# Rewriting later weights as bf16 in DRAM, and other orders of work at three seams of a transformer layer

## What was changed

It has four parts. (1) During the projections GpSimd's queue copies w_rg, w_ga, w_gb, w_proj_ret, w_out, w_proj_na and the first half of w_up from float32 to bf16 scratch in DRAM, 23 steps, one in every seventh slot from slot 34; the later loads into SBUF read those copies, those of w_up from SyncE's queue. (2) In a slot with two pairs the group is split in two halves of four matmuls, with the first PV product and the next scores between them; VectorE and ScalarE follow that order. (3) At the start, w1 blocks are issued as w_ada arrives, four x tiles get places of their own and early loads, the bias table is loaded later, and the first groups are in another order. (4) The first FFN unit runs in the last step of stage 3, and the drain of the last tiles is woven with units 1 to 4.

```diff
+    wx_d = dscr("wx", [11, 128, 4096], BF16)
+    wu_d = dscr("wu0", [6, 2, 128, 2048], BF16)
...
-        for j in range(4):
-            w.wait_ge(wa_ld[j], 16)
-        for cb in W1_ORDER:
+        for i_, cb in enumerate(W1_ORDER):
+            w.wait_ge(wa_ld[min(i_ + 1, 3)], 16)
             w.e.dma_start(out=w1[:, :, cb * 512:(cb + 1) * 512],
...
-    groups = groups_of(8)
-    for n_ in range(8):
+    groups = (groups_of(8)[0:4] + [("v", 8, 32), ("v", 8, 33)] + groups_of(0)[0:8]
+              + [(kind, 8, t) for t in (32, 33) for kind in ("rk", "r0", "r1")] + [("v", 0, t) for t in range(4)]
+              + [(kind, 0, t) for t in range(4) for kind in ("rq", "rk", "r0", "r1")])
+    for n_ in range(1, 8):
         groups += groups_of(n_)
...
+    def xsrc(m):
...
+        if m == 2:
+            return qring[:, 1, :, :].rearrange("p a n -> p (a n)").bitcast(F32)
+        if m == 3:
+            return T_all[:, 0:2, :].rearrange("p a n -> p (a n)")
+        if m == 4:
+            return PT_all[:, :, :].rearrange("p a n -> p (a n)").bitcast(F32)
+        if m == 5:
+            return Sf[:, :]
+        return xt_all[:, m % 2, :]
...
+            if s in pair2_at:
+                if s < NS:
+                    pe1_group(w, s, range(0, 4))
+                pe1_PV(w, pair_at[s])
+                if s + 1 in pair_at:
+                    pe1_S(w, pair_at[s + 1])
+                if s < NS:
+                    pe1_group(w, s, range(4, 8))
+            elif s < NS:
+                pe1_group(w, s, range(8))
...
+    def pool1_cv(w, i):
+        if i < 10:
+            src, c0 = WX[i]
+            w.e.dma_start(out=wx(i), in_=src[:, c0:c0 + 512].rearrange("(k p) n -> p k n", p=128)
+                          ).then_inc(cv_ok[0 if i < 4 else 1].sem, 16)
...
+            w.e.dma_start(out=wu(n, part), in_=w_up_d[:, c0:c0 + wu_cols(n)].rearrange("(k p) n -> p k n", p=128)
+                          ).then_inc(cv_ok[2].sem, 16)
+
+    cv_at = {34 + 7 * i: i for i in range(23)}
...
+            if j == 32:
+                pe5_unit(w, 0)
+            if d and j < 32:
                 pe3_tx(w, j - 3)
...
     def pe35(w):
-        pe5_unit(w, 0)
+        pe5_unit(w, 1)
         pe3_tm(w, 31)
-        pe5_unit(w, 1)
+        pe3_tx(w, 29)
+        pe5_unit(w, 2)
         pe3_wo(w, 31, 0)
         pe3_wo(w, 31, 1)
         pe3_tx(w, 30)
-        pe5_unit(w, 2)
         pe5_unit(w, 3)
+        pe5_unit(w, 4)
         pe3_tx(w, 31)
```

More of the change, by code:

```diff
@@ L336, in build @@
     w1_ld = slots("w1_ld", 7)
+    cv_ok = [w1_ld[i].after(16) for i in range(3)]
     S1 = sems("btab_ld ones_set a_ss g_ms1 g_rs1 a_xn p_xt v_hx p_ip a_ip v_ip g_qk p_qt a_qT "
@@ L354, in build @@
               "g_ms g_rstd a_xn2 p_tx v_h2")
-    A_ld = [x_ld[i].after(16 * 17) for i in range(2)]
+    A_ld = [x_ld[i].after(16 * 15) for i in range(2)]
     H_ld = [hx_st[i].after(16 * (5 if i == 0 else 4)) for i in range(2)]
-    B_ld = slots("B_ld", 2)
+    xs_ld = slots("xs_ld", 4)
+    B_ld = [xs_ld[i].after(16) for i in range(2)]
     N_ld = [wr_ld[i].after(16 * (46 if i < 1 else 45)) for i in range(3)]
-    xt3_ld = slots("xt3_ld", 2)
+    xt3_ld = [xs_ld[2 + i].after(16) for i in range(2)]
     x1_st = slots("x1_st", 2)
@@ L380, in sp0 @@
                           ).then_inc(wa_ld[j].sem, 16)
-    W1_ORDER = (1, 2, 4, 5, 6, 0, 3)
+            if j >= 2:
+                sp1_x(w, 2 * j - 2)
+                sp1_x(w, 2 * j - 1)
+    W1_ORDER = (1, 2, 0, 4, 5, 6, 3)
     def pool0(w):
@@ L494, in build @@
         n_, i_ = divmod(m - 2, 4)
-        x_at[3 * i_ if n_ == 0 else slot0(n_ - 1) + 7 * i_ + 4] = m
+        x_at[(0, 2, 4, 5)[i_] if n_ == 0 else (22, 27, 32, 37)[i_] if n_ == 1 else slot0(n_ - 1) + 7 * i_ + 4] = m
     for t in range(32):
-        q_at[slot0(t // 4) + ((14, 20, 27, 29) if t < 28 else (16, 20, 24, 28))[t % 4]] = t
+        q_at[slot0(t // 4) + ((17, 21, 25, 29) if t < 4 else (14, 20, 27, 29) if t < 28 else (16, 20, 24, 28))[t % 4]] = t
     for s_, qt in list(end_of_qt.items()) + list(end2_of_qt.items()):
@@ L511, in piece_slot @@
     def piece_slot(i):
-        return 14 + i * 8 // 5
+        return 18 + i * 4 // 3
     piece_at = {}
@@ L523, in build @@
     for k in range(35):
-        s0_ = 12 + 2 * k if k < 4 else ip_at["r1", (k - 4) // 4, k - 4] + 2
+        s0_ = 20 + 2 * k if k < 4 else ip_at["r1", (k - 4) // 4, k - 4] + 2
         for half in range(2):
@@ L555, in sp1_x @@
         src = x_d[t * 128:(t + 1) * 128, :] if t < 32 else ctx_d[(t - 32) * 128:(t - 31) * 128, :]
+        if 2 <= m < 6:
+            w.e.dma_start(out=xsrc(m), in_=src).then_inc(xs_ld[m - 2].sem, 16)
+            return
         w.wait_ge(S1["a_xn"], m - 1)
-        w.e.dma_start(out=xt_all[:, m % 2, :], in_=src).then_inc(x_ld[m % 2].sem, 16)
+        w.e.dma_start(out=xsrc(m), in_=src).then_inc(x_ld[m % 2].sem, 16)
     def sp1_piece(w, i):
@@ L629, in sp1_sf, with sp1_btab @@
             w.e.dma_start(out=sf_d[k - 3, :, :], in_=Sfb[:, :]).then_inc(S1["sf_st"].sem, 16)
+    def sp1_btab(w):
+        w.wait_ge(S0["ada_pe"], 4)
+        w.e.dma_start(out=btab[:, :, :, :].rearrange("p e h q -> p (e h q)"), in_=rpbg_d[:, :]).then_inc(S1["btab_ld"].sem, 16)
     def sp1(w):
@@ L633, in sp1 @@
             sp1_rope(w, t)
[L634 to L639, removed]
         sp1_hx(w, 1)
@@ L644, in sp1 @@
             m = x_at.get(s + 1)
-            if m is not None and m + 1 < 34:
-                sp1_x(w, m + 1)
+            if m is not None and 6 <= m + 2 < 34:
+                sp1_x(w, m + 2)
+            if s == 6:
+                sp1_btab(w)
             kind, n, t = groups[s - 2] if 2 <= s < NS + 2 else (None, 0, 0)
@@ L657, in sp1 @@
                 sp1_hx(w, m)
+            if s == 10:
+                for i in range(3):
+                    sp1_piece(w, i)
             for i in piece_at.get(s, ()):
@@ L673, in act1_sq @@
     def act1_sq(w, m):
-        w.wait_ge(x_ld[m % 2], 16 * (m // 2 + 1))
+        if 2 <= m < 6:
+            w.wait_ge(xs_ld[m - 2], 16)
+        else:
+            w.wait_ge(x_ld[m % 2], 16 * (m // 2 + 1 if m < 2 else m // 2 - 1))
         w.wait_ge(S1["p_xt"], m - 1)
-        w.e.activation(xn_all[:, m % 2, :], xt_all[:, m % 2, :], AF.Square, accum_out=ssA[:, m:m + 1]
+        w.e.activation(xn_all[:, m % 2, :], xsrc(m), AF.Square, accum_out=ssA[:, m:m + 1]
                        ).then_inc(S1["a_ss"].sem, 1)
@@ L680, in act1_xn @@
         w.wait_ge(S1["g_rs1"], m + 1)
-        w.e.activation(xn_all[:, m % 2, :], xt_all[:, m % 2, :], AF.Copy, scale=rsA[:, m:m + 1]
+        w.e.activation(xn_all[:, m % 2, :], xsrc(m), AF.Copy, scale=rsA[:, m:m + 1]
                        ).then_inc(S1["a_xn"].sem, 1)
@@ L747, in act1 @@
                 act1_P(w, after_main(s))
+            if s in pair2_at and s + 1 in pair_at:
+                act1_P(w, pair_at[s + 1])
             if s < NS:
@@ L759, in act1 @@
                 act1_sq(w, x_at[s + 4])
-            if s in pair2_at and s + 1 in pair_at:
-                act1_P(w, pair_at[s + 1])
         for h in range(4):
@@ L784, in pe1_free, with pe1_group @@
                 w.wait_ge(S1["v_d"], i + 1)
-    def pe1_group(w, s):
+    def pe1_group(w, s, kos):
         kind, n, t = groups[s]
@@ L791, in pe1_group @@
         c0 = {"q": 0, "k": 512, "v": 1024, "rq": 1536, "rk": 2048, "r0": 2560, "r1": 3072}[kind]
-        w.wait_ge(w1_ld[c0 // 512], 16)
-        w.wait_ge(S1["v_hx"], 2 if n == 8 else 4 * n + 6)
-        pe1_free(w, ("g", s))
+        if 0 in kos:
+            w.wait_ge(w1_ld[c0 // 512], 16)
+            w.wait_ge(S1["v_hx"], 2 if n == 8 else 4 * n + 6)
+            pe1_free(w, ("g", s))
         if kind in ("k", "q"):
@@ L797, in pe1_group @@
             c0 += t * 128
-            for ko in range(8):
+            for ko in kos:
                 i = w.e.matmul(pb[:, 0:ntok], w1[:, ko, c0:c0 + 128], hx[:, ko, 0:ntok], start=(ko == 0), stop=(ko == 7))
@@ L801, in pe1_group @@
             i_ = t % 4
-            for ko in range(8):
+            for ko in kos:
                 i = w.e.matmul(pb[:, :], hx[:, ko, i_ * 128:(i_ + 1) * 128], w1[:, ko, c0:c0 + 512],
                                start=(ko == 0), stop=(ko == 7))
-        i.then_inc(S1["p_ip"].sem, 1)
+        if 7 in kos:
+            i.then_inc(S1["p_ip"].sem, 1)
     def pe1_xT(w, m):
@@ L896, in pe1 @@
                 pe1_S(w, after_main(s))
-            if s < NS:
-                pe1_group(w, s)
+            if s in pair2_at:
[8 more added lines that the diff above has]
+                pe1_group(w, s, range(8))
             if s in x_at:
@@ L908, in pe1 @@
                 pe1_d(w, d_at[s])
-            if s in pair_at:
+            if s in pair2_at:
+                pe1_PV(w, pair2_at[s])
+            elif s in pair_at:
                 pe1_PV(w, pair_at[s])
[L911 to L914, removed]
     def dve1_hx(w, m, k0, k1):
@@ L922, in dve1_hx @@
             n = 8 if B == 2 else B - 3
```

(135 more changed lines are left out.)

## The computation

```python
hx = modulate(rmsnorm(x), sh1, sc1); hc = modulate(rmsnorm(ctx), csh1, csc1)  # from silu(c) @ w_ada
q, k, v, rq, rk, rv, rg, ga, gb = split(hx @ w_in)     # widths 3x512, 2x512, 1024, 1024, 1024, 1024
o_na  = neighbourhood_attention(q, k, v, ctx k, ctx v, bias)   # 8 heads, window 8 x 16 and all context keys
o_ret = groupnorm(retention(rope(rq), rope(rk), rv) in both directions) * silu(rg)   # 4 heads
x = x + g1 * ((sigmoid(ga) * (o_na @ w_proj_na) + sigmoid(gb) * (o_ret @ w_proj_ret)) @ w_out)
u = conv3(modulate(rmsnorm(x), sh2, sc2) @ w_up)       # width 2 x 2816, depthwise over tokens
x = x + g2 * ((silu(u_a) * u_v) @ w_down)
y = rmsnorm(x) * final_norm_g
```

## The kernel as it stood

| | before |
|---|---|
| time, median of 3 (lowest to highest) | 2501.22 us (2498.94 to 2502.97) |
| profiled execution | 2504.71 us, span of its slowest core 2503.1 us |
| span of the eight cores | 2484.6 to 2503.1 us, granted clock 0.981 to 0.986 |
| TensorE busy | 2347.8 us (94%) |
| VectorE, ScalarE, GpSimd busy | 1425.0, 1230.9, 1113.6 us |
| DMA queue 1 (SyncE) | 188326 packets, 257.56 MB |
| DMA queue 0 (GpSimd) | 43120 packets, 36.18 MB |
| chain that ended last | PE 81%, DMA 6%, DVE 5%, ACT 3%, issue 3% |

### One profiled run, no edit

The page is one execution under the profiler, slowest core; times in us unless marked ns, Lnnn a source line. Parts: engine busy times, 40 slices in busy tenths (PEclk is TensorE's granted clock), DMA queues, the critical chain, the costliest instruction groups (busy, mean ns, idle before and its releaser), DMA issues.

```text
span 2503.1 us, 48887 instructions; the slowest of 8 cores (2484.6 to 2503.1 us)
## 1 busy us (share of the span) xinstructions
PE 2347.8 (94%) x14996; PEld 1208.7 (48%) x14996; DVE 1425.0 (57%) x2850; ACT 1230.9 (49%) x1843; POOL 1113.6 (44%) x1693
## 2 busy tenths in 40 slices
PE   7689999999987899999999997899999999999998
PEld 7345555555544445554555553344444444444443
DVE  0346677777766355545555553777777455554452
ACT  2146777767766344544454443555565334433331
POOL 1054445544533455555555555534444334433333
PEclk9899999999998999999999999999999999999999
DMA  8934444344577733433343337998446122233122
GB/s 216 223 108 145 126 142 118 112 131 147 134 149 151 163 114 110 121 117 113 109 122 114 113 96 134 139 158 125 53 68 129 52 90 91 91 108 106 53 74 76
DMA packets 231699, 296.86 MB, mean 119 GB/s; under 512 B 48916, under 2 KB 176788, under 8 KB 231318
## 3 DMA queue, kind: packets, MB, share of 16 engines
q1 hardware_dynamic: 188326, 257.56, 37.0%
q0 software_dynamic: 43120, 36.18, 11.0%
HBM read 231.55 MB, written 98.31 MB: 132 GB/s over the span
## 4 chain that ended last, share of the span: by engine, by line
PE 81%; DMA 6%; DVE 5%; ACT 3%; issue 3%; POOL 1%; SPq 1%; DVEq 0%; ACTq 0%; POOLq 0%
PE psum_all L1888 22%; PE psum_all L1915 13%; PE psum_all L1346 12%; PE psum_all L803 9%; PE psum_all L1416 4%; PE psum_all L1397 4%; PE psum_all L799 4%; PE psum_all L872 2%; PE psum_all L412 2%; DMA t_h2b<-hx2T 1%; PE psum_all L889 1%; ACT t_mT L1601 1%; DVE t_rtmp L953 1%; DVE t_T L974 1%; PE psum_all L1387 1%
## 5 line engine op out<-in xcount | busy, mean ns | idle before, releaser
L1936 ACT ACTIVATE t_ct<-psum_all,sb_cst 128x512 f32<-128x512 f32 x352 | 271.6, 776 | 247.2 <-PE psum_all L1888 246.3
L1982 DVE SCALAR_TENSOR_TENSOR t_ct<-psum_all,sb_cst,t_ct 128x512 f32<-128x512 f32 x352 | 260.6, 748 | 134.9 <-ACT t_ct L1936 124.4
L2063 POOL TENSOR_TENSOR t_hT<-t_ct 128x512 bf16<-128x512 f32 (+1 forms) x176 | 192.3, 1093 | 302.3 <-ACT t_ct L1942 301.6
L1888 PE MATMUL psum_all<-t_h2b,t_w 128*128 128x512 bf16 x1408 | 308.8, 383 | 14.7 <-DMA t_w<-w_up 10.3
L1888 PE MATMUL psum_all<-t_h2b,t_wu 128*128 128x512 bf16 x1408 | 305.0, 379 | 0.0
L694 ACT ACTIVATE t_PT<-t_T 128x512 bf16<-128x512 f32 x312 | 188.3, 629 | 140.5 <-DVE t_T L974 130.4
L1989 DVE SCALAR_TENSOR_TENSOR t_ct<-psum_all,sb_cst,t_ct 128x512 f32<-128x512 f32 x352 | 246.6, 743 | 0.0
L1346 PE MATMUL psum_all<-t_w,t_hxi 128*128 128x512 bf16 x1024 | 237.4, 380 | 0.0
L974 DVE TENSOR_TENSOR t_T<-psum_all,t_btab 128x512 f32<-128x512 f32 x308 | 198.3, 685 | 67.0 <-PE psum_all L872 61.1
L1888 PEld LDWEIGHTS psum_all<-t_h2b,t_w 128*128 128x128 bf16 x1408 | 138.1, 98 | 184.2 <-issue 21.3
L1888 PEld LDWEIGHTS psum_all<-t_h2b,t_wu 128*128 128x128 bf16 x1408 | 137.4, 98 | 166.5
(11 more groups left out here) (164 smaller groups left out, 4022.7 us busy)
## 6 DMA issues: line engine op xcount, KB each, us to landing
t_regA<-x SPq DMA_DIRECT2D x32, 512.0 KB, 5.2
t_wr<-w_ada SPq DMA_DIRECT2D x128, 128.0 KB, 2.6
t_xt<-x SPq DMA_DIRECT2D x32, 512.0 KB, 6.3
x<-t_x SPq DMA_DIRECT2D x32, 512.0 KB, 3.8
t_h2b<-hx2T SPq DMA_DIRECT2D x16, 1024.0 KB, 17.5
t_x1b<-x SPq DMA_DIRECT2D x32, 512.0 KB, 4.2
y<-t_x SPq DMA_DIRECT2D x31, 512.0 KB
t_w<-w_in POOLq DMA_DIRECT2D x11, 1024.0 KB, 22.4
```

The costliest lines, as they stand in the source:

```text
L1888: i = w.e.matmul(banks[bk][:, 0:FB].rearrange("p (c n) -> p c n", c=4), wu[:, k, part * 1408 + fp * 128:part * 1408 + (fp + 1) * 128], h2b ...
L1936: w.e.activation(ct_all[:, F % 3, part, 0:FB], banks[UP_BANKS[u % 6]][:, 0:FB], AF.Identity, scale=cw[:, fch, 2:3], bias=cbias[:, fch:fch ...
L1982: w.e.scalar_tensor_tensor(ct[:, 1:FB + 1], pu[:, 0:FB], cw[:, fch, 1:2], ct[:, 1:FB + 1], ALU.mult, ALU.add).then_inc(S5["v_c1"].sem, 1)
L2063: w.e.tensor_tensor(hT_all[:, q % 2, fp, 0:n], ct_all[:, F % 3, 0, j0:FB + 2], ct_all[:, F % 3, 1, j0:FB + 2], ALU.mult).then_inc(S5["g_h" ...
```

## Expected

TensorE was taken to bound the kernel, with gains only where it idles or has a low clock, at three seams. 18 + 18 + 16 - 8 = 44 us gave 2457 us, range 2436 to 2484.

## On the chip

New time over old: 0.9853, so faster.

The kernel went from 2502.09 us (median of 4 runs) to 2466.78 us; the ratio is 0.9853, with a 95% interval of 0.9821 to 0.9884. On either side one of the four executions was a slow one (2743.02 and 2664.49 us), and the ratio leaves these out. The profiled execution took 2458.98 us, the shortest of its runs, against 2504.71 us before; spans of the cores are 2444.2 to 2457.4 us (2484.6 to 2503.1 before), granted clocks 0.989 to 0.992 (0.981 to 0.986).

A forecast was written before the change was run, and what follows sets the result against it.

The forecast's parts named there:

- The start: 60 to 180 us: early x tiles and w1, later bias table and reordered first work regain 18 of 32.7 us idle.
- The end of the projections and the beginning of stage 3: 720 to 900 us, 30.5 us idle: split groups fill the softmax wait, bf16 copies halve reads; 18 us gained.
- The seam to the FFN: 1500 to 1700 us, 26.2 us idle: bf16 copies and a unit ahead of the last step return 16 us.
- The price of the rewrites: During the projections: 23 rewrites, which GpSimd must issue between its rotary sums, charged at 8 us.
- the feared case: Projections: each issue holds GpSimd 2 to 3 us, stalling attention; 58 us lost, about 2507 us; chance of slower 0.06.
- The step that failed: Projections: DMA engines at 0.53 have room for 23 rewrites, some 34 MB read and 17 MB written.

## Looking back

### Why the prediction was right, and where its terms were off

The forecast was 2457 us (2436 to 2484) and faster with a chance of 0.90; measured were 2466.78 us and a ratio of 0.9853 (0.9821 to 0.9884), some 37 us. The sum was 44 us of gain. Between the two profiled executions the same work, marked on TensorE's timeline, gained 42.4 us, but the one after was the fastest of its kernel. Against that pair the four terms were off by -5, +2, +5 and -4 us, so that the sum came so near is partly luck.

The main cause is the bf16 copies of the later weights. Without them, and with all else of the change, the kernel took 0.9937 of the time before: about 16 of the 37 us are left, and 21 us, 0.84%, are the copies', net of what making them costs. With the copies of w_up alone left out it took 0.9900, so by these ratios they are worth some 12 us. A 512 KB piece of w_up landed in 23.8 us when it was turned to bf16 on the way, through GpSimd's queue, and in 7.3 us from the copy, through SyncE's; how much of this is the type, the layout or the queue is open. The copies of w_up shorten the last seam, from the last gate matmul of stage 3 to the first down product, from 426.0 to 408.0 us; those of the gate and projection weights shorten the stretch from the first to the last gate matmul, which took 735.6 us with no copies and 720.8 with these alone.

- The start was put at 18 us, of 32.7 us that TensorE stood idle. It brought 12.9 us up to the attention's first scores (170.0 to 157.1 us). With all copies left out the projections began 11.6 us earlier than before and kept 9.5 us of it up to query tile 27, so the part works; the term was some 5 us too high. TensorE's wait for the normalised tiles was 25.0 to 33.4 us on the eight cores and is 14.1 to 15.4; which part of the new start does this no run tells. The wait for the normalised and modulated tile hx after w_ada (5.4 us) and the one for the retention state Sf (7.5 before, 8.3 after) stayed.
- The end of the projections and the beginning of stage 3 was put at 18 us, by the split of the groups and by shorter loads. It brought 20.4 us: 12.0 from query tile 27 to the first gate, and 8.4 between the gates. The two are separate causes. With the groups whole again the first went back from 69.1 to 81.4 us and the waits for T, the scores with their bias, from 3.2 to 9.3 us, while the second did not move. The second lies at the beginning of stage 3: the wait for w_proj_ret, 1.7 to 8.5 us on the eight cores before, is gone. A part of it is lost again, for the wait for the first retention state was 1.7 to 4.7 us and is 8.2 to 9.6.
- The seam to the FFN was put at 16 us and brought 21.4 (429.4 to 408.0 us). The prediction named the copies and an FFN unit put ahead of the last step, and these are not equals. The new order with float32 w_up took 426.0 us, hardly less than the 429.4 before: the wait for xn, the normalised tile (8.9 us on every core), was gone, but the one for w_up, at most 10.3 us before, became 15.3 to 19.1. The copies with the old order took 416.7 us, with a wait of 5.3 us for xn. Only both together give 408.0. A unit put ahead of a wait helps once its own weights are there.
- The price of the rewrites, the copying itself, was put at 8 us, for GpSimd's issues. It is 10 to 14 us (query tile 0 to tile 27: 537.4 us without copies, 547.6 to 551.6 with them), and the reason was wrong. An issue held GpSimd for 0.87 us, not for the 2 to 3 of the feared case. What is paid is the other transfers' latency. Read on one core, with the copying begun later: beside a rewrite the store of a retention state landed in 12.4 us rather than 3.5, ScalarE waited up to 6.8 us to fill its one buffer again, TensorE waited 4.7 us for the exponentials, and its granted clock was 0.66 in the mean of these 10 us. The step that failed is that DMA engines busy for 0.53 of the time leave room for the rewrites: an average share says nothing of a short store's time to land.
- With that store taken off ScalarE's path the stretch from query tile 0 to 3 fell from 69.4 to 60.5 us, which shows this wait as its cause; but tile 3 to 27 took 483.1 us, 6 more than without copies, and the total didn't fall by a measurable amount. With the copying begun 22 slots later (a slot is one group of eight matmuls) the loss moved with it (59.8 us in the first stretch, 14.7 more than without copies in the second). Most of the price is paid where the rewrites begin: with only the first 11 of the 23 it was 14 us, as much as with all. Why it is hardly paid again while they go on stays open. One explanation would be that the cores, in step at first, are spread afterwards; no run here tests it.

In the Trainium skill, DMA: Bandwidth & Descriptors, section "Queues, rings and completion order", each DMA engine takes turns between the queues that have work, a packet at a time. The traces agree as far as they reach: small stores on SyncE's queue took three and a half times as long to land beside the rewrites on GpSimd's queue (12.4 against 3.5 us, 9.0 against 2.4), yet one issued 0.5 us after a rewrite landed in 13.0 us, ahead of that rewrite's 18.0. How long one queue is served before the next no run here shows.

### What to carry to other kernels

When a weight has to change type, do it where DMA is slack and TensorE full, and read the finished copy at the seam: what counts there is when the weight lands. Before adding background traffic, list which short stores are waited for by an engine that refills a single buffer, for these pay first. When work is moved ahead of a wait, check that its inputs are there, or the wait only changes its name.

### What was not expected of the hardware

A DMA issue of GpSimd for a rewrite from float32 to bf16, DRAM to DRAM, 1 MB written, held that engine for 0.85 to 0.88 us. In the whole change, on core 7, the first rewrites landed in 17.6 and 16.4 us and the later ones of this size in 11 to 16 us; from query tile 3 to 27, where most of them run, TensorE lost only 1.2 us (478.2 against 477.0 us without them). From the first down product to the end all eight kernels took 541.6 us; the differences between them all lie ahead of it.
